# Expert up products on TensorE: two of three row blocks by seven block products with weight sums on VectorE

### Which function is being tuned?

```python
def swiglu(h, w_gate, w_up, w_down):
    return (jax.nn.silu(h @ w_gate) * (h @ w_up)) @ w_down

def moe_swiglu(h, router_w, router_b, w_gate, w_up, w_down):
    ...
    gates = jax.nn.softmax(top_vals, axis=-1)          # the two largest of 8 logits
    combine = jnp.sum(jax.nn.one_hot(top_idx, N_EXPERTS, dtype=jnp.float32) * gates[..., None], axis=1)
    out = jnp.zeros_like(t)
    for e in range(N_EXPERTS):
        out = out + combine[:, e:e + 1] * swiglu(t, w_gate[e], w_up[e], w_down[e])
```

### Which lines change?

In passes 1 to 7 the wide up products of row blocks 0 and 1 are formed by seven block products instead of eight (Winograd's form of Strassen's scheme). The contraction is cut into four groups g of two steps, the 512 columns into two halves of 256. Four of the products need sums of weight blocks (t1 to t4, 128 x 1024 elements each), which VectorE forms; four need sums of row blocks (`asum`). Row block 2 stays direct. For each of the four groups TensorE first does the direct products (block 2 and three of the seven), then the four summed ones of each group, then the narrow products, blocks 0 and 1 before block 2. The sums of group 0 go to separate tiles; those of groups 1 to 3 overwrite the weights in the ring, after the direct products of the group. VectorE puts the seven products together in PSUM and SBUF. Pass 0 is left as it was.

```diff
+            def whole_blocks(p, g):
+                for m in (4 * g, 4 * g + 2):
+                    pe.wait_ge(slot_full[m], 16 * (before[m] + p + 1))
+                for kc in range(2):
+                    at = 4 * g + 2 * kc
+                    both = ring[:, at:at + 2, :].rearrange("p a (b n) -> p (a b) n", b=2)
+                    ins = strips(4, 0, both, hg[:, 2 * g + kc, 2 * BLOCK:CAP], g == 0 and kc == 0, g == 3 and kc == 1)
...
+                (b11, b12), (b21, b22) = halves(g, 0), halves(g, 1)
+                ins = strips(0, T, b21, hg[:, 2 * g + 1, 0:BLOCK], g == 0, False)
...
+                ins = strips(0, 0, b11, hg[:, 2 * g, 0:BLOCK], False, g == 3, 0 if g == 0 else None)
...
+                if g == 0:
+                    pe.wait_ge(s_asum, ASUM0 + 4 * p)
+                ins = strips(1, 0, b22, asum[:, 2, g, :], g == 0, False, 2 if g == 0 else None)
...
+                if g in (1, 2):
+                    ins.then_inc(s_blocks, 1)
+
+            def summed_blocks(p, g):
+                (b11, b12), (b21, b22) = halves(g, 0), halves(g, 1)
+                t1, t3, t2, t4 = apart if g == 0 else (b11, b12, b22, b21)
+                pe.wait_ge(s_wsum, wsum_count(p, g) + 1)
+                ins = strips(2, 0, t1, asum[:, 0, g, :], g == 0, False)
...
+                pe.wait_ge(s_wsum, wsum_count(p, g) + 2)
+                strips(3, 0, t3, asum[:, 3, g, :], g == 0, g == 3)
+                pe.wait_ge(s_wsum, wsum_count(p, g) + 3)
+                ins = strips(2, T, t2, asum[:, 1, g, :], False, g == 3, 4 * g if g in (1, 2) else None)
...
+                pe.wait_ge(s_wsum, wsum_count(p, g) + 4)
+                ins = strips(1, T, t4, hg[:, 2 * g + 1, BLOCK:2 * BLOCK], False, g == 3, 4 * g + 2 if g in (1, 2) else None)
...
+            def up_seven(p):
+                pe.wait_ge(s_hg_low, p + 1)
+                pe.wait_ge(s_hg_high, p + 1)
...
+                for g in range(4):
+                    whole_blocks(p, g)
+                for g in range(4):
+                    summed_blocks(p, g)
+                up_narrow(p, range(2), ((5, 0), (5, 2 * NARROW)))
+                pe.wait_ge(s_hid, HIDS * p + 1)
+                up_narrow(p, range(2, BLOCKS), {2: (4, 0)})
...
+                def weight_blocks(g):
+                    (b11, b12), (b21, b22) = halves(g, 0), halves(g, 1)
+                    t1, t3, t2, t4 = apart if g == 0 else (b11, b12, b22, b21)
+                    if g == 0:
+                        for m in (0, 2):
+                            dve.wait_ge(slot_full[m], 16 * (before[m] + p + 1))
+                    elif g < 3:
+                        dve.wait_ge(s_blocks, BLOCKS0 + 2 * (p - 1) + g)
+                    else:
+                        dve.wait_ge(s_up, up_count(p) + 4)
+                    dve.tensor_tensor(t1, b12, b11, ALU.subtract).then_inc(s_wsum, 1)
+                    dve.tensor_tensor(t3, b22, b12, ALU.subtract).then_inc(s_wsum, 1)
+                    dve.wait_ge(s_wsum, wsum_count(p, g) + 1)
+                    dve.tensor_tensor(t2, b22, t1, ALU.subtract).then_inc(s_wsum, 1)
+                    dve.wait_ge(s_wsum, wsum_count(p, g) + 3)
+                    dve.tensor_tensor(t4, b21, t2, ALU.subtract).then_inc(s_wsum, 1)
...
+                    weight_blocks(0)
                     weighted_rows(p)
+                    for g in range(1, 4):
+                        weight_blocks(g)
+                    seven()
+                    hidden(0, 0, WIDE, [part4, part2], (2, 0, 1), 1)
...
+                row_blocks()
```

More of the change, by code:

```diff
@@ L352, in program, with halves @@
         ygate = cos
+        def halves(g, kc):
+            at = 4 * g + 2 * kc
+            pair = ring[:, at:at + 2, :].rearrange("p a (b s n) -> p (a b) s n", b=2, s=2)
+            return pair[:, :, 0, :], pair[:, :, 1, :]
+        apart = h[:, 0:4, :], h[:, 4:8, :], *(htok[:, i, :].rearrange("p (j n) -> p j n", j=QUADS) for i in range(2))
+        asum = spare[:, 512:1024].rearrange("p (i g n) -> p i g n", i=4, g=4)
+        part1, part2, part4 = sin[:, :], var[:, 0:T], var[:, T:2 * T]
         slot_full = [sem(f"slot_full{s}") for s in range(MSLOTS)]
@@ L386, in program @@
         s_pool = sem("s_pool")
+        s_blocks, s_wsum, s_asum, s_parts = s_iscore, s_topk, s_dmask, s_isum
+        BLOCKS0, WSUM0, ASUM0, PARTS0 = 8, 32, 2, 17
         U = plan_units(slot_used, aux_done)
@@ L504, in raw_step, with up_count, wsum_count @@
             return {2: 0, 4: 5}[r] + k
+        UPS = 19
+        def up_count(p):
+            return UPS * (p - 1) + 2 * QUADS * BLOCKS
+        def wsum_count(p, g):
+            return WSUM0 + 16 * (p - 1) + 4 * g
         def tap(i, j, n):
@@ L544, in emptied @@
             def emptied(m, p):
-                if m in (14, 15):
-                    return s_up, QUADS * (HIDS * p - BLOCKS)
+                first = isinstance(p, int)
+                if m in (14, 15) or m in (12, 13) and not first:
+                    return s_up, QUADS * BLOCKS if first else up_count(p - 1) + 7
                 if m == 21:
-                    return s_up, QUADS * HIDS * p
+                    return s_up, up_count(p)
                 if m == MSLOTS - 1:
@@ L579, in _, with refill @@
                 sp.dma_start(moe_pair(m), lasts[0] if m == MSLOTS - 1 else experts[m // 2]).then_inc(slot_full[m], 16)
-            with sp.Fori(1, EXPERTS - 1) as p:
+            for m in range(0, MSLOTS, 2):
+                sp.wait_ge(*emptied(min(m + 1, MSLOTS - 1), 1))
+                sp.dma_start(moe_pair(m), lasts[1] if m == MSLOTS - 1 else experts[MSLOTS // 2 + m // 2]).then_inc(slot_full[m], 16)
+            def refill(p, expert):
                 for m in range(0, MSLOTS, 2):
+                    if m < 4:
+                        sp.wait_ge(s_wsum, wsum_count(p - 1, 0) + m + 2)
                     sp.wait_ge(*emptied(min(m + 1, MSLOTS - 1), p))
-                    sp.dma_start(moe_pair(m), weights(m, p)).then_inc(slot_full[m], 16)
+                    sp.dma_start(moe_pair(m), weights(m, expert)).then_inc(slot_full[m], 16)
+            with sp.Fori(2, EXPERTS - 1) as p:
+                refill(p, p)
             sp.wait_ge(s_routed, 2)
@@ L587, in _ @@
                 expert = sp.value_load(ints[0:1, bass.ds(p, 1)], min_val=0, max_val=EXPERTS - 1)
-                for m in range(0, MSLOTS, 2):
-                    sp.wait_ge(*emptied(min(m + 1, MSLOTS - 1), p))
-                    sp.dma_start(moe_pair(m), weights(m, expert)).then_inc(slot_full[m], 16)
+                refill(p, expert)
             for k in range(4):
@@ L674, in _ @@
                 pool.dma_start(hgtok[0:CAP, :], hrows[bass.ds((p + 1) * CAP, CAP), :]).then_inc(rows_in, 16)
+            pool.wait_ge(slot_used[4], len(range(4, U["moe"].pos, RING)) + 2 * passes)
+            pool.tensor_tensor(stats[:, 0, 0:1], eps[:, :], eps[:, :], ALU.add)
             pool.wait_ge(s_routed, 2)
@@ L1269, in combine, with up_wide @@
                                 ins.then_inc(s_lastscatter, 1)
-            def up_wide(p, first):
+            def up_wide(p):
                 pe.wait_ge(s_hg_low, p + 1)
[L1274 to L1277, removed]
                 for k in range(KC):
-                    if first and k == 4:
+                    if k == 4:
                         pe.wait_ge(s_hg_high, 1)
@@ L1291, in up_wide, with strips @@
                                 ins.then_inc(slot_used[m], 1)
-            def up_narrow(p, first):
+            def strips(b, at, moving, stationary, start, stop, used=None):
+                for j in range(QUADS):
+                    ins = pe.matmul(banks[BLOCK * j:BLOCK * (j + 1), b, at:at + moving.shape[2]], stationary, moving[:, j, :],
+                                    start=start, stop=stop, skip_group_check=True)
+                    if used is not None:
+                        ins.then_inc(slot_used[used + j // 2], 1)
+                return ins
@@ new lines, in whole_blocks @@
+            def whole_blocks(p, g):
+                for m in (4 * g, 4 * g + 2):
+                    pe.wait_ge(slot_full[m], 16 * (before[m] + p + 1))
+                for kc in range(2):
+                    at = 4 * g + 2 * kc
+                    both = ring[:, at:at + 2, :].rearrange("p a (b n) -> p (a b) n", b=2)
+                    ins = strips(4, 0, both, hg[:, 2 * g + kc, 2 * BLOCK:CAP], g == 0 and kc == 0, g == 3 and kc == 1)
+                if g == 3:
+                    ins.then_inc(s_up, 1)
+                (b11, b12), (b21, b22) = halves(g, 0), halves(g, 1)
+                ins = strips(0, T, b21, hg[:, 2 * g + 1, 0:BLOCK], g == 0, False)
+                if g == 3:
+                    ins.then_inc(s_up, 1)
+                ins = strips(0, 0, b11, hg[:, 2 * g, 0:BLOCK], False, g == 3, 0 if g == 0 else None)
+                if g == 3:
+                    ins.then_inc(s_up, 1)
+                if g == 0:
+                    pe.wait_ge(s_asum, ASUM0 + 4 * p)
```

(117 more changed lines are left out.)

### What did one profiled run look like?

How to read it: one execution, slowest core, us unless ns; L and a number is a source line. 1 busy time by engine, 2 the same in 40 slices (tenths; PEclk the granted TensorE clock), 3 DMA queues, 4 the chain that set the end, 5 groups by cost and what they waited for, 6 DMA issues and landing times.

```text
span 1270.5 us, 26799 instructions
## 1 busy us (share of the span) xinstructions
PE 1237.5 (97%) x10712; PEld 940.5 (74%) x10712; DVE 665.6 (52%) x1669; ACT 282.9 (22%) x749; POOL 75.4 (6%) x134
## 2 busy tenths in 40 slices
PE   6999999999999999999999999999999999999997
PEld 4758888999999768689999997877654455445444
DVE  5455563888888735646766776873631011101104
ACT  4332303212112422730000004465200000000001
POOL 0100000000000000000000000100000000000020
PEclk9999999999999999999999999999999999999999
DMA  9999874477777583045777684797599999999990
GB/s 348 413 400 414 325 283 149 171 282 261 273 276 271 205 311 106 21 163 216 266 276 278 255 315 170 269 373 219 219 401 407 407 420 407 408 421 409 407 365 33
DMA packets 74181, 368.77 MB, mean 290 GB/s; under 512 B 8355, under 2 KB 8611, under 8 KB 49338
## 3 DMA queue, kind: packets, MB, share of 16 engines
q1 hardware_dynamic: 56594, 271.22, 56.3%
q0 software_dynamic: 17520, 96.64, 20.0%
HBM read 347.76 MB, written 20.06 MB: 290 GB/s over the span
## 4 chain that ended last, share of the span: by engine, by line
PE 94%; DVE 2%; ACT 2%; DMA 1%; SPq 1%; issue 0%; DVEq 0%
PE banks L962 21%; PE banks L700 18%; PE banks L1286 13%; PE banks L949 12%; PE banks L1335 9%; PE banks L1310 5%; PE banks L725 4%; PE banks L819 2%; PE banks L779 2%; PE banks L1029 2%; PE banks L878 1%; PE banks L862 1%; DMA ring<-stream 1%; PE banks L889 1%; SPq L528 0%; PE banks L869 0%
## 5 line engine op out<-in xcount | busy, mean ns | idle before, releaser
L1745 DVE CUSTOM_DVE_ANT_0 side<-side 128x1024 f32<-128x1024 f32 x128 | 151.1, 1220 | 31.1 <-DMA side<-ada 31.0
L1286 PE MATMUL banks<-ring,arena 128*32 128x512 f32 x1536 | 166.3, 592 | 0.7 <-DVE arena L2247 0.7
L949 PE MATMUL banks<-arena,ring 128*128 128x256 f32 x704 | 160.2, 380 | 0.0
L700 PE MATMUL banks<-h,ring 128*128 128x256 f32 x640 | 142.8, 381 | 2.1 <-ACT arena L1385 1.9
L949 PEld LDWEIGHTS banks<-arena,ring 128*128 128x128 f32 x704 | 130.2, 190 | 17.2 <-issue 1.4
L700 PEld LDWEIGHTS banks<-h,ring 128*128 128x128 f32 x640 | 120.4, 190 | 22.3 <-ACT arena L1385 3.4
L1286 PEld LDWEIGHTS banks<-ring,arena 128*32 128x32 f32 x1536 | 50.0, 110 | 112.0 <-issue 110.9
L2350 DVE TENSOR_TENSOR arena<-arena,banks 128x256 f32<-128x256 f32 (+1 forms) x48 | 15.2, 330 | 178.8 <-ACT arena L1680 178.8
L700 PE MATMUL banks<-arena,ring 128*128 128x256 f32 x384 | 84.1, 380 | 0.5 <-ACT arena L1476 0.5
L962 PEld LDWEIGHTS banks<-h,ring 128*128 128x128 f32 x672 | 81.5, 192 | 2.1
L962 PE MATMUL banks<-arena 128*128 128x128 f32 x672 | 81.9, 275 | 0.0
(11 more groups left out here) (339 smaller groups left out, 1549.9 us busy)
## 6 DMA issues: line engine op xcount, KB each, us to landing
ring<-stream SPq DMA_DIRECT2D x247, 512.0 KB, 5.5
ring<-experts SPq DMA_DIRECT2D x96, 1024.0 KB, 14.5
side<-ada POOLq DMA_DIRECT2D x64, 1024.0 KB, 7.6
side<-experts SPq DMA_DIRECT2D x24, 1024.0 KB, 14.4
arena<-experts SPq DMA_DIRECT2D x8, 1024.0 KB, 14.4
yrows<-side POOLq DMA_DIRECT2D x1, 6144.0 KB, 42.6
hrows<-side POOLq DMA_DIRECT2D x1, 5632.0 KB, 26.2
arena<-lasts SPq DMA_DIRECT2D x8, 512.0 KB, 14.3
```

The source lines that it names most:

```text
L700: last = pe.matmul(bank(u, a, a + T), ring[:, s, (k0 + kc) * P:(k0 + kc + 1) * P], moving[:, kc, :], start=(kc == 0), stop=(kc == kn - 1))
L949: last = pe.matmul(banks[:, 4 + c // 2, (c % 2) * T:(c % 2 + 1) * T], ring[:, s, c * P:(c + 1) * P], hid[:, j % 2, :], start=False, stop=F ...
L1286: ins = pe.matmul(banks[BLOCK * j:BLOCK * (j + 1), t, :], hg[:, k, BLOCK * t:BLOCK * (t + 1)], ring[:, m, (j % 2) * 512:(j % 2 + 1) * 512] ...
L1745: dve.tensor_tensor_reduce(weights, weights, cond[:, 0 if layer0 else 1, :], 1.0, 0.0, ALU.mult, ALU.add, accum_out=msum[:, n:n + 1]).then ...
```

### How long did it take before?

| what | value |
|---|---|
| time, median of 3 runs | 1274.4 us |
| profiled execution: its own time | 1272.13 us |
| profiled execution: its span | 1270.5 us |
| granted TensorE clock, mean | 0.999 |
| TensorE busy | 1237.5 us, 97% |
| VectorE busy | 665.6 us, 52% |
| ScalarE busy | 282.9 us, 22% |
| wide up products (L1286), 8 passes | 166.3 us |
| narrow up products (L1310), 8 passes | 63.9 us |
| chain that ended last, share of TensorE | 94% |
| expert weights into the ring, 1 MB each: issue to landing | 14.5 us |

### What was predicted before the run?

The prediction took VectorE's chain of weight sums to bound the wide part, using up TensorE's 11 us gain. Adding 0.3 us a pass (2 us in seven) and 0.5 us in the first gave 1277 us, range 1270 to 1281 us.

### Did it help?

The edit hardly moved the run time (+0.39%).

The changed kernel takes 1277.99 us (median of 9 runs, 1276.9 to 1279.76) where the kernel before takes 1273.5 us (9 runs beside it, 1271.57 to 1274.64). The ratio is 1.0039 with a 95% interval of 1.0029 to 1.0049: slower by 4.5 us. A second series on another occasion gave 1277.95 against 1273.05 us, ratio 1.0038 (1.0024 to 1.0052).

What follows compares the result with a forecast made beforehand.

Steps and rivals of the forecast that it cites:

- the saving would be spent on VectorE: Wide part, passes 1 to 7: TensorE's gain (19.0 instead of 20.6 us) goes in waiting for weight sums; +0.3 us a pass.
- The duration of a sum of 1024 elements: Weight sums on VectorE: 0.53 us above 512 elements, so 1.13 us independent, 1.26 us dependent, 4.65 us a group.
- the DMA engines would not matter: Expert passes: DMA is saturated, but weights land about 15 us after issue, read 43.6 us later, so they have slack.
- combining the seven products hides behind the narrow run: After the wide part: about 5.5 us of combining on VectorE hides behind 8 us of narrow products.
- Pass 1: First changed pass: row sums and the first group's weight sums stand ahead on VectorE as well, +0.5 us.
- The sum: Over the seven changed passes: +0.3 us each, 2 us in seven, and +0.5 us in the first; forecast 1277 us.
- the largest of the three chances: Whole kernel's time: slower 0.42, against within 0.2% 0.33 and faster 0.25.

### Why was the prediction right, and where it was short?

**Main cause.** The change saves TensorE 1.65 us of matmuls in a pass, but in passes 2 to 7 the last three block products (in pass 1 the last four) wait for weight sums that VectorE forms one after another, and that costs 1.93 us, slightly more than is saved: a steady pass went from 43.59 to 43.86 us. So about 11 us of saving came to nothing, and a small loss was left. Two runs show it with numbers. With the same work in another order, the narrow products of one row block put between the summed products of groups 2 and 3, the waits for sums were gone, a pass took 41.95 us and the kernel 1261.9 us, against 1278.0 us with the change and about 1273 us before. With the sums cut to one column a pass took 41.94 us as well. About half of the measured loss of 4.5 us is something else, a stop of TensorE in pass 1 that is told below and whose cause stays open.

**That the saving would be spent on VectorE** was right, to 0.1 us. The prediction had a sum start at 6.3 us, 4.65 us a group, the last one ready at 20.3 us and the narrow run starting at 20.9 us. The trace has 6.27, 4.67, 20.36 and 20.87 us. One more operation of the size of a sum lengthened the pass by 1.23 us, so there is no slack between VectorE's chain and TensorE.

**The duration of a sum of 1024 elements**, estimated from sums of 256 and 512 elements as 0.53 us above the latter, was right: 1.14 us from one to the next where independent, 1.25 us where the predecessor's result is needed, 1.22 us long. The Trainium skill, page "VectorE: DVE Perf Modes", section "The TRN2 errata — SBUF-src ops pay a fixed extra latency per instruction", gives (N + 151) / 0.96 ns for a float32 sum of two tensors, from which I estimate 1224 ns for 1024 elements. The trace agrees: one such sum is recorded with 1.22 to 1.23 us.

**That the DMA engines would not matter** was right. They are busy at 1.01 of a pass, but the weights lie ready: with a pass shortened to 41.95 us TensorE still never waited for the ring, with transfers landing 15.6 us after their issue.

**That combining the seven products hides behind the narrow run** was right: VectorE's work on them, gating and transposes included, took 4.9 us (1066.80 to 1071.67 us in pass 3; put at 5.5 us), and TensorE goes from the narrow products to the transposes without a gap, and a pass outside its wide part is as long as before.

**Pass 1** is the mis-sized term. It was put at 0.5 us more than the others, for row sums and sums of group 0 that stand ahead on VectorE. In the wide part it was 0.8 us (21.64 us against 20.87 us in one trace), or 1.1 us where half clock set in at its end (21.97 us in the other). With the sums of group 0 moved into pass 0 it was gone (20.89 us). Behind the wide part came something that the prediction had not at all: the narrow run of pass 1 took 9.7 us to its end instead of 7.9 us, and the down products 14.7 us instead of 14.3 us, 2.2 us together. In the trace at full clock TensorE stopped for 1.28 us in the narrow run with nothing to wait for in the profile.

**The sum.** Six steady passes of 0.27 us are 1.6 us. Pass 1 adds 1.0 to 1.4 us over before in its wide part and 2.2 us behind it. That makes 4.8 to 5.2 us; measured were 4.5 us between the medians, and 4.8 us between the mean spans of executions with the same mean clock of 0.998 (nine of before, 1271.2 us, four of the change, 1276.0 us). The prediction had 2.6 us. Its 1277 us came near the measured 1278.0 us partly by luck: it started from a median of 1274.4 us out of three runs, where nine gave 1273.5 us, and that covers 0.9 us of the 1.9 us by which the rise was put too low. The direction, slower by more than 0.2%, had been given the largest of the three chances, 0.42, but the forecast time itself lay only at that border.

**What stays open.** That TensorE's stop in pass 1 is a late load of instructions is argued, not shown. For it speaks that a transfer of 0.02 MB of instructions was under way each time 2 to 3 us before TensorE went on (in 979.5 to 980.0 us with the end of the stop at 982.17 us), that the stop comes only in the first pass of the loop, at the same record in the four traces that keep the narrow products in one run at full clock, and that the kernel before, whose pass has fewer TensorE instructions, took 43.62 us in pass 1 and so lost nothing there. Against leaning on it stands that such transfers run in the kernel before too (one in 979.5 to 980.0 us) without a stop. The loss came with the block products in every form that was run, but not of one size: against its own later passes, pass 1 took 1.8 us more with the sums reduced, 1.6 us with the narrow products moved, and 1.4 us with the first sums formed ahead, where the change lost 2.2 us behind its wide part. The Trainium skill, page "Runtime: NRT & Kernel Launch", section "Instruction fetch mechanics", says that each engine fetches its instructions in blocks through a DMA queue of its own, and that a taken branch to a place not yet loaded makes it wait; no run here took the branch or the block size as its variable.

### What carries over to other kernels?

Trading matmul columns for sums on another engine pays only if the sums are ready when TensorE comes to them: write down when the first sum may start, the spacing of the operations and when the last one is needed, before counting columns. If the chain ends late, look first for work of TensorE that doesn't need it and put it ahead of the last sums; here moving 2.7 us of products to that place turned a loss of 4.5 us into a gain of 11 us. Count a wait from start to start and not by the idle time alone (1.93 us against 1.29 us here). A loop body that is changed may also cost something once, in its first pass.

### What did the runs show of the hardware?

Sums of 128 x 1024 float32 elements on VectorE, one after another, start 1.14 us apart when independent and 1.25 us apart when one needs the result of the one before, though each is recorded with 1.22 us.

TensorE can stand still with reason "issue" in the first pass of a loop: 0.5 to 1.3 us in the narrow run, in the four traces with the narrow products in one run where the clock was full.

The granted clock fell to 0.50 (1.2 GHz) for about 3.4 us at a place where both kernels have the same instructions and TensorE was busy all the time before, in four of the seven traces, at a cost of 1.7 us; what brings it on is open. It is one reason why traces 7.0 us apart stood for medians 4.5 us apart, and why a single execution with such a stretch is no measure of a change of a few microseconds.
